# Output projection of a hybrid decoder layer: 1056 tokens as 512 + 512 + 32 columns on three banks

## The edit

The banks of the output projection take tokens 0 to 511, 512 to 1023 and 1024 to 1055 (TP is 1024, TS is 32). ScalarE's copies and TensorE's products follow; the wait for the low part of the last inner tile counts the thirds that a bank needs.

```diff
+        WIDE = ((0, 512), (512, 512), (TP, TS))
...
                     n0, o = N_OUT + j, 2 * i + j
-                    for t in range(NG):
+                    for t, (c, n) in enumerate(WIDE):
                         done(act, n0 + 2 * i, t)
-                        A.activation(x1[:, bass.ds(o, 1), TN * t:TN * t + TN], dense[t][:, 0:TN].rearrange("p (o t) -> p o t", o=1), ACT.Copy).then_inc(sem(f"d_free{t}"), 1)
+                        A.activation(x1[:, bass.ds(o, 1), c:c + n], dense[t][:, 0:n].rearrange("p (o t) -> p o t", o=1), ACT.Copy).then_inc(sem(f"d_free{t}"), 1)
...
                     n0, o = N_OUT + j, 2 * i + j
-                    for t in range(NG):
-                        job(pe, n0, n0 + 2 * i, t, before_last=lambda: pe.wait_ge(sem("h_lo"), 40 + t))
+                    pe.wait_ge(sem("w_split"), n0 + 2 * i + 3)
+                    for t, (c, n) in enumerate(WIDE):
+                        pe.wait_ge(sem(f"d_free{t}"), n0 + 2 * i)
+                        for k in range(KD):
+                            if k == KD - 1:
+                                pe.wait_ge(sem("h_lo"), (41, 42, 42)[t])
+                            for p, (w, x) in enumerate(((WH, hH), (WH, hL), (WL, hH))):
+                                ins = PE.matmul(dense[t][:, 0:n], w[:, n0 % 2, k, :], x[:, k, c:c + n], start=(k == 0 and p == 0), stop=(k == KD - 1 and p == 2))
+                        ins.then_inc(sem("d_done"), 1)
```

## What the kernel has to compute

```python
merged = jax.nn.sigmoid(gate_a) * (o_a @ w_br_a) + jax.nn.sigmoid(gate_b) * (o_b @ w_br_b)
x = x + merged @ w_out                       # the output projection, float32
h2 = rms_norm(x, norm2)
x = x + jnp.square(jax.nn.relu(h2 @ w_up)) @ w_down
```

## The kernel as it stood

| | us |
|---|---|
| time, median of two runs | 1805.66 (1804.18 and 1807.13) |
| span of the profiled execution (the page gives no other time for it) | 1805.7 |
| TensorE matmuls busy | 1761.9 (98% of the span) |
| TensorE weight loads busy | 1711.4 (95%) |
| VectorE, ScalarE, GpSimd busy | 730.7, 611.4, 488.6 |

### One profiled run, no edit

How to read it: one execution, slowest core, us unless ns; L and a number is a source line. 1 busy time by engine, 2 the same in 40 slices (tenths; PEclk the granted TensorE clock), 3 DMA queues, 4 the chain that set the end, 5 groups by cost and what they waited for, 6 DMA issues and landing times.

```text
span 1805.7 us, 32551 instructions
## 1 busy us (share of the span) xinstructions
PE 1761.9 (98%) x13848; PEld 1711.4 (95%) x13848; DVE 730.7 (40%) x1480; ACT 611.4 (34%) x1357; POOL 488.6 (27%) x296
## 2 busy tenths in 40 slices
PE   7999999999999999999999999999999999999997
PEld 6899999999999998898899999999999999999997
DVE  6933814616513133435762265213531253125323
ACT  6623533434334334444343333102320132013313
POOL 1131121311221111111354354323431243224510
PEclk9999999999999999999999999999999999999999
DMA  6333223313325435576443223111211121112212
GB/s 167 98 83 95 67 82 97 105 50 104 87 89 163 157 96 163 178 222 194 146 147 96 68 74 94 58 40 56 89 52 48 53 88 59 47 53 87 83 36 85
DMA packets 243053, 173.98 MB, mean 96 GB/s; under 512 B 20630, under 2 KB 232067, under 8 KB 242524
## 3 DMA queue, kind: packets, MB, share of 16 engines
q1 hardware_dynamic: 207580, 131.28, 24.9%
q10 hardware_dynamic: 35328, 40.62, 6.8%
HBM read 134.14 MB, written 48.15 MB: 101 GB/s over the span
## 4 chain that ended last, share of the span: by engine, by line
PE 91%; DVE 6%; issue 1%; ACT 1%; DMA 1%; POOL 0%; ACTq 0%; DVEq 0%; SPq 0%; POOLq 0%
PE dense L211 44%; PE dense L236 27%; PE dense L2221 5%; PE work L1536 2%; PE work L211 1%; PE work L1585 1%; PE work L1529 1%; PE work L1054 1%; PE work L1546 1%; DVE xs L378 1%; PE work L1159 1%; PE work L1146 0%; PE work L2169 0%; PE work L1156 0%; PE work L1179 0%
## 5 line engine op out<-in xcount | busy, mean ns | idle before, releaser
L200 POOL TENSOR_TENSOR WL<-Wraw,WH 128x1024 fp32r<-128x1024 f32 (+1 forms) x124 | 297.4, 2399 | 958.7 <-ACT WH L195 841.1
L236 PE MATMUL dense<-hH,WH 128*128 128x352 f32 x1104 | 369.7, 335 | 0.5 <-POOL WL L200 0.5
L236 PE MATMUL dense<-hH,WL 128*128 128x352 f32 x1104 | 356.0, 322 | 0.0
L236 PE MATMUL dense<-hL,WH 128*128 128x352 f32 x1104 | 355.1, 322 | 0.0
L211 PE MATMUL dense<-hH,WH 128*128 128x352 f32 x840 | 272.4, 324 | 0.0
L211 PE MATMUL dense<-hL,WH 128*128 128x352 f32 x840 | 269.3, 321 | 0.0
L211 PE MATMUL dense<-hH,WL 128*128 128x352 f32 x840 | 269.2, 321 | 0.0
L211 PE MATMUL dense<-gH,WH 128*128 128x352 f32 x768 | 247.5, 322 | 1.4 <-POOL WL L200 0.8
L211 PE MATMUL dense<-gL,WH 128*128 128x352 f32 x768 | 247.8, 323 | 0.0
L211 PE MATMUL dense<-gH,WL 128*128 128x352 f32 x768 | 247.8, 323 | 0.0
L195 ACT ACTIVATE WH<-Wraw 128x1024 fp32r<-128x1024 f32 (+1 forms) x125 | 129.8, 1038 | 260.9 <-PE dense L211 241.4
(11 more groups left out here) (364 smaller groups left out, 2462.5 us busy)
## 6 DMA issues: line engine op xcount, KB each, us to landing
Wraw<-in_w_in SPq DMA_DIRECT2D x51, 512.0 KB, 4.4
Wraw<-in_w_up SPq DMA_DIRECT2D x32, 512.0 KB, 4.0
Wraw<-in_w_down SPq DMA_DIRECT2D x32, 512.0 KB, 3.6
cache<-in_cache_win SPq DMA_DIRECT2D x20, 512.0 KB, 7.1
qkv_scratch<-fill ACTq DMA_DIRECT2D x54, 176.0 KB, 2.0
raw<-qkv_scratch SPq DMA_DIRECT2D x6, 1584.0 KB, 10.7
out_win_s<-in_cache_win ACTq DMA_DIRECT2D x16, 512.0 KB, 3.9
gb_scratch<-fill ACTq DMA_DIRECT2D x24, 176.0 KB, 3.4
```

Of the source, the lines that this page charges most:

```text
L200: G.tensor_tensor(WL[:, s, 0:k], Wraw[:, s, 0:k], WH[:, s, 0:k].bitcast(F32), ALU.subtract).then_inc(sem("w_split"), 1)
L236: ins = PE.matmul(dense[t][:, 0:TN], w[:, s, k, :], x[:, k, TN * t:TN * t + TN], start=(k == 0 and i == 0), stop=(k == KD - 1 and i == 2))
```

## Measured

Slower: a run takes 1.5% more time than it did.

The changed kernel took 1833.09 us (median of two runs, 1833.01 and 1833.17) against 1805.66 us before: a ratio of 1.0148, 95% interval 1.0131 to 1.0165, or 27.4 us more. The span of the profiled execution is 1831.4 us.

The account below looks back on a forecast made before the run. The prediction took TensorE as the bound: wide products 87.7 us plus short ones 21.1 less the old 90.4 gave 18.4 us more, about 16.5 with a fixed part. It forecast 1823 us, likely 1814 to 1828.

Parts of the forecast that it names:

- The step that TensorE is the bound, and that copies and waits cost nothing: Output projection: TensorE busy all 13.00 us, so only its products count; ScalarE's copies stay in slack, moved waits add nothing.
- The step that wide products cost by their columns: Output projection: cost in proportion to columns, 0.228 us for 512 columns, 87.7 us for the 384 wide products.
- The step that a short product costs a weight load, 0.11 us: Output projection: behind 32 columns the full 128x128 weight load isn't hidden, 0.11 us each, 21.1 us for 192.
- The sum: Output projection: 87.7 + 21.1 - 90.4 = 18.4 us more, or about 16.5 us with the fixed part.
- slow rival: Short products can't overlap load (0.19 us) and product (0.16 us): 67.2 us, not 21.1, about 1870 us; chance 0.04.
- The step that failed: that the clock of the stage before the change holds after it: Output projection: TensorE read at the full granted clock, 1.00, before the change; new products priced without any lower clock.
- fixed part: Output projection: if 0.01 us of each wide product were fixed, the 384 would be 2 us cheaper.

Follow-up runs that it names:

- run 24: Not a follow-up run: 'run' is a verb here; TensorE had run 24 products of 32 columns in a row in the changed kernel.

## Review

### Why the forecast of 1823 us was too low

The forecast was 1823 us, with 1814 to 1828 as the likely range; the measured 1833.09 us lies above it. The direction and most of the loss were right, and one cost was missing.

**The main cause.** Cutting the 1056 tokens in 512 + 512 + 32 columns, in place of three times 352, made the output projection 27.8 us longer (101.5 to 129.3 us). Of that, 18.8 us are weight loads that 192 products of 32 columns no longer hide, and 9.0 us come with half-clock stretches that follow six of the eight rows of 24 such products. With the short bank filled up to 224 columns, at the same 0.11 us a product, the clock stayed at 1.00 through the projection and the kernel took 1823.5 us, although it computed more.

**The step that TensorE is the bound, and that copies and waits cost nothing: right.** With 21 of every 24 short products left out the kernel took 1806.5 us, a ratio of 1.000 to the kernel before (0.9991 to 1.0010). Two banks of 512 columns, the longer copies and the moved waits cost nothing that this can measure.

**The step that wide products cost by their columns: right.** 0.228 us was forecast for 512 columns; starts 0.23 us apart were measured. Banks of 512 + 272 + 272 columns gave the time of before (ratio 1.0004).

**The step that a short product costs a weight load, 0.11 us: right.** It was sized on four earlier products of 32 columns, and 0.11 us was measured here too. With half the weight columns a short product took 0.058 us, and the kernel 1815.5 us. The Trainium skill, page "TensorE: Matmul & The Clock Gate", section "LDWEIGHTS (loading the stationary operand)", puts a load at its columns divided by 1.2 in ns, which would be an estimate of 107 ns for 128 columns and 53 for 64. These runs agree within 0.005 us.

**The sum: right for what it held.** 18.4 us were forecast and 18.8 us measured where the clock stayed up. The forecast took 0.157 us for a product of 352 columns from three steps; over a whole block it is 0.159, which with 0.232 us for 512 columns makes up the difference. With each short product behind a wide one, the projection took 120.1 us, also 18.6 us more than before. The forecast's slow rival, in which load and product don't overlap, used 0.16 us for a product of 32 columns, which no line of the trace before shows; the runs rule that rival out with 0.11 us for load and product together.

**The step that failed: that the clock of the stage before the change holds after it.** The forecast read a granted clock of 1.00 in a stage where every dense product had 352 columns, priced the new sequence at that clock, and named no rival in which it falls. In the changed kernel the granted clock fell to 0.50 (1.2 GHz) behind six of the eight rows of short products. Wide products then stood 0.43 us apart instead of 0.23, and the lost clock adds up to 10.2 us when the granted clock is summed over the stage, to 9.0 us when the length of the stage is compared with that at full clock. Before it fell, TensorE had run 24 load-bound products in a row and a part or all of the transposes behind them. At the wide products' rate (0.232 us for 512 columns) 32 columns would take an estimated 0.0145 us of each 0.111. It is not the transposes next to the short products: with the short bank moved between the two wide ones, the clock still fell in five blocks, and the kernel took 1833.3 us. And it is not the number of short products or of shown loads: with both unchanged, but a wide product after each short one, the clock stayed at 1.00.

The profile's busy time of TensorE could have misled here: it shows the engine busy for all of a stretch of 13 us in which the clock was 0.87 on average. The Trainium skill, page "TensorE: Matmul & The Clock Gate", section "Why this matters for your kernels", ties throughput drops in mid-kernel to idle gaps between bursts of matmuls. No idle gap stands in these 13.00 us, and the clock fell all the same; the measurement decides. Elsewhere the kernel before does show a fall behind idle time: TensorE stood idle for 2.42 us up to 849.46 us, and from 850 to 852 us its clock was 0.50. The forecast read the clock only inside the projection.

What stays open: why two of the eight blocks kept the full clock, how few short products in a row would be harmless, and what in such a row brings the clock down. A row of 24 products of 0.058 us each, with half of the weight columns, left the clock alone.

### What to carry to other kernels

A matmul that is shorter than the load of the next weights costs the load, so split a token axis evenly, or at least so that no piece falls below it: here 272 columns were free and 32 cost 0.11 us. Before you price a new sequence at the old clock, look for long rows of load-bound products in it: here rows of 24 were paid twice, with 18.8 us in themselves and with 9.0 us in the half clock that the wide products behind them then got. If a short piece can't be avoided, let it take turns with wide ones: with the first bank of 512 alone and the second in turn with the short one, the kernel took 1826 us instead of 1833.

### What the runs showed of the hardware that was not expected

- More columns made the kernel faster: 224 columns in place of 32 in the short bank, 1823.5 us in place of 1833.1, since both cost 0.11 us of load and only the wider one kept the clock at 1.00.
- The granted clock fell to 0.50 with TensorE busy all the time by the profile, and in all six cases it fell 0.3 to 1.5 us after the row of short products had ended: they ran at 1.00, and the transposes and wide products behind them paid.
- A wide product cost 0.232 us for 512 columns, 0.125 for 272 and 0.159 for 352 (12.70 us from one block's transposes to the next before the change, less 1.25 us for the transposes and the slower start behind them, over 72 products), in proportion to columns within 2% (0.453, 0.460 and 0.452 ns a column): from 352 to 512 columns there was no fixed part to save by using fewer, wider products.
